# Who adds the second half of the up rows in the odd tiles of the expert gathers

## The chip, the cores and the metric

The kernel runs on one core of a Trainium2 chip. The metric is the device time of one execution in microseconds (us). The time that counts is the median of several executions without the profiler; the rows below come from one further execution with it.

## What is computed

Two transformer blocks on 256 tokens of width 1024, all in float32. The first block has two layers, which also carry 256 context tokens. Each block ends its layers with a PEER layer: every token picks 128 experts (8 heads x 16) out of 16384 by product keys, and each expert is one row of a table `peer_down` and one row of a table `peer_up`. The reference, cut to that layer:

```python
def one(args):
    hh, ee, gg = args            # 128 tokens x 1024, 128 experts each, 128 gates each
    a = jnp.einsum("tkd,td->tk", peer_down[ee], hh, preferred_element_type=jnp.float32)
    act = (gg * jax.nn.gelu(a)).astype(hh.dtype)
    return jnp.einsum("tk,tkd->td", act, peer_up[ee])
```

For each token this is 128 dot products with gathered down rows, then a weighted sum of 128 gathered up rows.

## The kernel before

**Gathers.** A tile is 128 tokens, one per partition. A unit is one expert slot of a tile: an indirect DMA brings, for each of the 128 tokens, the 1024-wide down row of its k-th expert, and later another brings the up row. Each is 128 x 1024 float32, 512 KB. There are three gathers: the first over four tiles (the two x tiles, then the two context tiles of layer 0), the second over two tiles (layer 1), the third over two tiles (the second block, tables `peer_u` and `peer_v`). That is 8 tiles of 128 units.

**Steps of a gather.** `gather` exists once per engine and all five are walked with the same step number s. At step s:

- GpSimd (`Pool.gather`, `fetch`, L2998) issues the down row of unit s and the up row of unit s - 18 (`LAG`). It has five buffers for down rows and five for up rows, and waits (`freed`) until the unit that last used a buffer is done with it. In the last 18 steps, when no down rows are left, up rows use all ten buffers.
- VectorE (`Vector.gather`) makes the dot product of the down row (one `stt` over 128x1024 with accumulation, L876), and every 16 units multiplies gelu outputs by the gates.
- ScalarE makes the gelu of 16 dot products, and for each unit the diagonal matrix `K.dg` of its 128 weights (four buffers).
- TensorE (`Tensor.gather`, `mm`, L1651) multiplies that diagonal with the up row and accumulates in PSUM: columns 0 to 511 in `K.ap`, columns 512 to 1023 in `K.av`.

**Who adds what.** TensorE always adds the left half. The right half goes by the tile's number n within its gather: in even tiles TensorE adds it too, in odd tiles VectorE does, with `stt(K.av, src, w, K.av, ...)` over 128x512, one per unit. The odd tiles are tiles 1 and 3 of the first gather and tile 1 of the second and third: 4 of 8. The counts `halves`, `shared` and the semaphore `up_vector` tell GpSimd and the DMA queue of SyncE when VectorE is done with a buffer; `up_tensor` tells it for TensorE. After unit 127 `fold` scales both halves and adds them to the residual.

**Background.** `weave` lets each engine interleave the steps of a gather with the units of other stages in a fixed program order. Beside the first gather run the queries, the whole context branch of layer 0 (attention, gates, projection, its queries) and the start of layer 1; beside the second, the remaining queries, then the norm and seven weight blocks of the second block's input projection; beside the third, the remaining queries alone. When the background of a gather is used up, its steps follow one another without anything between. Between the gathers are stages without gathered rows, which wait for the fold of the last tile.

**Reading instructions.** One `matmul` of the code on float32 operands is two MATMULs (and two LDWEIGHTS) in the trace. `arena` is all of SBUF, `ps` all of PSUM.

Of the kernel before, what the change touches and what calls it, by code (L numbers as in the profile page):

```python
# [12 lines left out]
M, AD, SU = ALU.mult, ALU.add, ALU.subtract  # L13
# [9 lines left out]
def const_tables():  # L23
# [11 lines left out]

    a = 2.0 * np.pi * ((t[:, None] * t[None, :]) % 256) / 256.0
    c["cos"] = halves(np.cos(a) / 16.0)
    c["sin"] = halves(np.sin(a) / 16.0)
    pool = np.zeros((4, 256, 256))
    for g, w in enumerate(WINDOWS):  # L40
        lo, hi = np.clip(t - w // 2, 0, 256), np.clip(t - w // 2 + w, 0, 256)
        for u in range(256):
            pool[g, lo[u]:hi[u], u] = 1.0 / (hi[u] - lo[u])
        pool[g] -= np.eye(256)
    c["pool"] = np.stack([halves(p) for p in pool], 1)
    freq = np.float32(10000.0) ** (-np.arange(0, 16, 2, dtype=np.float32) / np.float32(16))
    ang = np.stack([(t // 64)[:, None] * freq, (t % 64)[:, None] * freq], 1).astype(np.float32)
# [36 lines left out]
GK = 16  # L84
LAG = GK + 2
NEXT = 128
# [47 lines left out]
class Walk:  # L134
# [150 lines left out]

    def halves(self, u):

        return self.shared + sum(min(max(0, u - n * NEXT), NEXT) for n in (1, 3))

    def units_of(self, n):  # L290
        for _ in range(n):
# [192 lines left out]
    def gather(self, tiles, tables, gelu, rows):  # L484
        total = NEXT * len(tiles)
        for s in range(total + LAG):
            yield (tiles[s // NEXT], s % NEXT // 32) if s < total and s % 32 == 0 else None
        self.base += total
        self.shared += total // 2

    def down_place(self, s):

# [363 lines left out]
class Vector(Walk):  # L856
# [451 lines left out]
    def gather(self, tiles, tables, gelu, rows):  # L1308

        K, S = self.K, self.S  # L1310
        base, total = self.base, NEXT * len(tiles)
        for s in range(total + LAG):
            n, k = divmod(s, NEXT)
            yield (tiles[n], k // 32) if s < total and k % 32 == 0 else None
            if s < total:
                c = base + s
                if k == 0:
                    self.wait_ge(*self.next(S.row_in_psum))
                d, there = self.down_place(s)
                self.wait_ge(*there)  # L1320
                self.stt(d, d, 1.0, K.HP, M, M, inc=self.inc(S.down), free=True, accum=K.AA[n % 2][:, k:k + 1])
            if s >= GK + 1 and (s - 1) % GK == 0 and s - 1 <= total:
                n_, g = divmod((s - 1) // GK - 1, NEXT // GK)
                ks = slice(GK * g, GK * g + GK)
                self.wait_ge(*self.next(S.activated))
                w = K.AW[n_ % 2]
                self.tt(w[:, ks], w[:, ks], K.GT[:, tiles[n_], ks], M, inc=self.inc(S.weighted), free=True)
                self.weighted = self.own()
            u = s - LAG
            if u >= 0:  # L1330
                n, k = divmod(u, NEXT)
                c = base + u
                w = K.AW[n % 2][:, k:k + 1]
                buf, there = self.up_place(u, total)
                if n % 2:
                    self.wait_ge(*there)
                    if k % GK == 0:
                        self.wait_ge(*self.weighted)
                src = buf[:, 512:1024]
                if n % 2 and self.halves(u):  # L1340
                    self.wait_ge(S.up_vector, self.halves(u))
                if n % 2 == 0:
                    pass
                elif k == 0:
                    self.wait_ge(S.tile_done, c // NEXT)
                    self.ts(K.av, src, w, None, M, None, inc=self.inc(S.up_vector), free=True)
                else:
                    self.stt(K.av, src, w, K.av, M, AD, inc=self.inc(S.up_vector), free=True)
                if k == NEXT - GK:
                    gate = self.row()  # L1350
                if k == NEXT - 1:
                    self.fold(tiles[n], c, *gate)
        self.base += total
        self.shared += total // 2
        self.gathers += 1

    def fold(self, t, c, n0, gr, g_in):
# [288 lines left out]
class Tensor(Walk):  # L1646
# [436 lines left out]
    def gather(self, tiles, tables, gelu, rows):  # L2083

        K, S = self.K, self.S
        base, total = self.base, NEXT * len(tiles)
        for s in range(total + LAG):
            n, k = divmod(s, NEXT)
            yield (tiles[n], k // 32) if s < total and k % 32 == 0 else None
            u = s - LAG  # L2090
            if u >= 0:
                n, k = divmod(u, NEXT)
                c = base + u
                self.wait_ge(S.diagonal, c + 1)
                buf, there = self.up_place(u, total)
                self.wait_ge(*there)
                if k == 0 and c:
                    self.wait_ge(S.sum_read, c // NEXT)
                ins = self.mm(K.ap, K.dg[c % 4], buf[:, 0:512], k == 0, k == NEXT - 1)
                if n % 2 == 0:  # L2100
                    ins = self.mm(K.av, K.dg[c % 4], buf[:, 512:1024], k == 0, k == NEXT - 1)
                ins.then_inc(*self.inc(S.up_tensor))
        self.base += total
        self.gathers += 1
# [822 lines left out]
class Pool(Walk):  # L2927
# [25 lines left out]
    def gather(self, tiles, tables, gelu, rows):  # L2953

        K, S = self.K, self.S
        base, total = self.base, NEXT * len(tiles)
        down, up = tables
        for s in range(total + LAG):
            n, k = divmod(s, NEXT)
            yield (tiles[n], k // 32) if s < total and k % 32 == 0 else None  # L2960
            if s < total:
                c = base + s
                if k in self.K.routed_at[tiles[n]]:
                    self.wait_ge(*self.next(S.routed))
                if s >= ND:
                    self.wait_ge(S.down, c - ND + 1)
                elif base:
                    self.freed(0, total)
                o, there = self.down_place(s)
                self.fetch(o, down, K.EI[:, tiles[n], k:k + 1], there[0])  # L2970
            u = s - LAG
            if u >= 0:
                n, k = divmod(u, NEXT)
                c = base + u
                i = u - (total - LAG)
                if i < 0:
                    self.freed(max(0, u - NU + 1), total)
                elif i >= ND + NU:
                    self.freed(u - ND - NU + 1, total)
                elif i % 2 == 0:  # L2980
                    self.freed(total - LAG + i // 2 - NU + 1, total)
                else:
                    self.wait_ge(S.down, base + total + i // 2 - ND + 1)
                o, there = self.up_place(u, total)
                self.fetch(o, up, K.EI[:, tiles[n], k:k + 1], there[0])
        self.base += total
        self.shared += total // 2
        self.gathers += 1

    def freed(self, n, total):  # L2990
# [6 lines left out]
    def fetch(self, o, table, idx, there):  # L2997
        self.e.indirect_dma_start(out=o, out_offset=None, in_=table,  # L2998
                                  in_offset=bass.IndirectOffsetOnAxis(ap=idx.bitcast(U32), axis=0)).then_inc(there, 16)


class Sync(Walk):

    def fetch(self, s, f, src):

        if s.n > 1:
            self.wait_ge(*self.K.marks["w", s.i, s.n - 1])
        if s.i == 2 and self.halves_in:
            self.wait_ge(*self.K.marks["sums", self.halves_in])
        if s.i == 2 and self.base:  # L3010
            self.wait_ge(self.S.down, self.base)
            self.wait_ge(self.S.up_tensor, self.base)
            self.wait_ge(self.S.up_vector, self.shared)
        self.e.dma_start(f(s.ap), src).then_inc(self.S.w[s.i], 16)

    def block(self, src, c0, n, slot=None):
# [355 lines left out]
```

## Time and profile before

| | |
|---|---|
| median of 3 executions (range) | 4314.2 us (4313.2 to 4322.02) |
| the profiled execution | 4326.06 us |
| its span, first to last instruction | 4324.2 us |
| mean granted TensorE clock | 0.860 |
| TensorE matmul busy | 3383.3 us, 78% |
| VectorE busy | 2578.8 us, 60% |
| ScalarE busy | 826.9 us, 19% |
| GpSimd busy | 2037.9 us, 47% |
| moved by DMA | 1330.31 MB, mean 308 GB/s |

The busy shares are means over stages that differ much. What an engine's work costs has to be read stage by stage: the stretches between 470 and 2066 us, 2275 and 3034 us, and 3629 and 4324 us are the three gathers.

### The profile page before, as it was taken

What the parts mean: (1) busy time and instruction counts of PE and PEld (TensorE: products, weight loads), DVE (VectorE), ACT (ScalarE), POOL (GpSimd) and SP (SyncE); (2) the same over time, 40 slices, a digit from 0 to 9 for tenths busy, and PEclk for the clock granted to TensorE, in tenths of its full rate; (3) what the DMA queues carried; (4) which work ended last, traced back from release to release, by engine and by line L of the source; (5) the groups of instructions that cost most, each with busy time, mean ns of one, the idle gap of its engine ahead of it and who ended that gap; (6) DMA issues with size and microseconds to landing.
All of it is one profiled execution on the core that took longest, in us unless ns stands there. A gap on an engine that the chain in (4) does not pass through costs nothing.

```text
span 4324.2 us, 36003 instructions
## 1 busy us (share of the span) xinstructions
PE 3383.3 (78%) x11238; PEld 1718.3 (40%) x11238; DVE 2578.8 (60%) x5492; ACT 826.9 (19%) x1942; POOL 2037.9 (47%) x2148
## 2 busy tenths in 40 slices
PE   6879687988678689977688866767758886987777
PEld 2348452456334246511345422212336654432111
DVE  1321768566687853677347775577454336785776
ACT  1220111322111122211211111111132111111111
POOL 0110466655466745676106765566000002777775
PEclk9889899999879999956898998866868998999656
DMA  6563799999999979999749999999300006999999
GB/s 220 199 244 146 276 391 366 382 372 404 368 398 374 385 279 356 399 409 409 286 148 388 392 390 362 392 406 409 112 0 1 1 33 234 387 408 393 409 409 369
DMA packets 380788, 1330.31 MB, mean 308 GB/s; under 512 B 39500, under 2 KB 44876, under 8 KB 377016
## 3 DMA queue, kind: packets, MB, share of 16 engines
q0 software_dynamic: 313344, 1141.10, 68.1%
q1 hardware_dynamic: 61104, 164.18, 10.2%
q10 hardware_dynamic: 6152, 22.74, 1.4%
q8 instruction: 93, 1.52, 0.1%
q14 instruction: 95, 0.78, 0.0%
HBM read 1326.69 MB, written 1.17 MB: 307 GB/s over the span
## 4 chain that ended last, share of the span: by engine, by line
PE 19%; DMA 14%; DVE 8%; POOL 5%; issue 4%; ACT 2%; ACTq 0%; DVEq 0%; POOLq 0%
PE ps L1651 18%; DMA arena<-in_peer_up,arena 6%; POOL arena L2998 5%; DMA arena<-in_peer_v,arena 4%; DVE arena L863 3%; DVE arena L876 2%; ACT arena L2404 2%; DMA arena<-in_ada_w 1%; DMA arena<-in_peer_u,arena 1%; DMA arena<-in_peer_down,arena 1%; PE ps L1657 1%; DVE arena L884 0%; DVE arena L1242 0%; DVE arena L1247 0%; DVE arena L1258 0%
## 5 line engine op out<-in xcount | busy, mean ns | idle before, releaser
L1651 PE MATMUL ps<-arena 128*128 128x512 f32 (+9 forms) x10500 | 3272.0, 493 | 747.4 <-DMA arena<-in_peer_up,arena 290.2
L1651 PEld LDWEIGHTS ps<-arena 128*128 128x128 f32 (+4 forms) x10500 | 1622.3, 198 | 2324.5 <-issue 1291.5
L876 DVE SCALAR_TENSOR_TENSOR arena<-arena,ps 128x1024 f32<-128x1024 f32 x1024 | 1240.0, 1216 | 443.2 <-DMA arena<-in_peer_down,arena 293.0
L2998 POOL DMA_INDIRECT arena<-in_peer_down,arena x768 | 746.2, 972 | 691.1 <-DVE arena L880 266.1
L2998 POOL DMA_INDIRECT arena<-in_peer_up,arena x768 | 734.3, 956 | 434.9 <-PE ps L1651 267.0
L2404 ACT ACTIVATE arena<-arena 128x128 f32<-128x128 f32 (+3 forms) x1245 | 447.1, 385 | 1872.6 <-PE ps L1651 971.9
L2998 POOL DMA_INDIRECT arena<-in_peer_u,arena x256 | 249.4, 974 | 700.1 <-DVE arena L880 605.9
L876 DVE SCALAR_TENSOR_TENSOR ps<-arena,ps 128x512 f32<-128x512 f32 x508 | 383.1, 754 | 96.8 <-DMA arena<-in_peer_up,arena 69.8
L2404 ACT ACTIVATE arena<-ps 128x512 f32<-128x512 f32 (+5 forms) x357 | 192.6, 539 | 1133.3 <-PE ps L1651 792.5
L863 DVE TENSOR_TENSOR arena<-ps,arena 128x512 f32<-128x512 f32 (+3 forms) x192 | 131.3, 684 | 312.7 <-PE ps L1651 273.6
L2998 POOL DMA_INDIRECT arena<-in_peer_v,arena x256 | 241.6, 944 | 93.7 <-PE ps L1651 45.5
L1657 PE MATMUL ps<-arena 128*128 128x128 f32 (+2 forms) x738 | 137.0, 325 | 187.5 <-DVE arena L863 117.7
L863 DVE TENSOR_TENSOR arena<-arena 128x512 f32<-128x512 f32 (+8 forms) x404 | 247.8, 613 | 43.9 <-ACT arena L2404 20.8
L863 DVE TENSOR_TENSOR arena<-arena,ps 128x256 f32<-128x256 f32 (+1 forms) x134 | 73.0, 545 | 309.3 <-PE ps L1651 285.4
L1657 PEld LDWEIGHTS ps<-arena 128*128 128x128 f32 (+2 forms) x738 | 100.7, 161 | 274.6 <-issue 158.3
L880 DVE COPY arena<-ps 128x512 f32<-128x512 f32 (+5 forms) x69 | 39.6, 574 | 208.0 <-PE ps L1651 162.2
L2404 ACT ACTIVATE arena<-ps,arena 128x256 f32<-128x256 f32 (+2 forms) x140 | 71.1, 508 | 410.6 <-PE ps L1651 371.8
L2944 POOL DMA_DIRECT2D arena<-in_w_mod x40 | 30.6, 765 | 234.8 <-PE ps L1651 172.4
L2404 ACT ACT_TABLE_LOAD x86 | 110.3, 1283 | 69.7 <-DVE arena L863 29.9
L876 DVE DVE_READ_ACCUMULATOR arena<-arena,ps 128x1 f32 x1024 | 84.7, 83 | 0.0
L884 DVE TENSOR_REDUCE arena<-ps 128x1 f32<-128x512 f32 (+2 forms) x50 | 30.3, 606 | 86.1 <-PE ps L1651 85.9
L1237 DVE MAX8 arena<-ps 128x8 f32<-128x128 f32 x128 | 28.6, 287 | 80.1 <-PE ps L1651 79.5
(34 smaller groups left out, 565.2 us busy)
## 6 DMA issues: line engine op xcount, KB each, us to landing
arena<-in_w_mod POOLq DMA_DIRECT2D x40, 1024.0 KB, 5.7
arena<-in_gate_blocks SPq DMA_DIRECT2D x16, 2048.0 KB, 10.5
arena<-in_w_in SPq DMA_DIRECT2D x14, 2048.0 KB, 13.3
arena<-in_w_pq SPq DMA_DIRECT2D x13, 2048.0 KB, 18.0
arena<-in_ada_w POOLq DMA_DIRECT2D x24, 1024.0 KB, 6.2
arena<-in_w_out SPq DMA_DIRECT2D x8, 2048.0 KB, 10.9
arena<-in_gate_blocks SPq DMA_DIRECT2D x8, 1792.0 KB, 10.2
arena<-mod_scratch ACTq DMA_DIRECT2D x26, 512.0 KB, 9.3
```

Of the source, the lines that this page charges most:

```text
L863: self.e.tensor_tensor(o, a, b, op).then_inc(*(inc or self.inc(self.S.vec)))
L876: self.e.scalar_tensor_tensor(o, a, s, b, op0, op1, accum_out=accum).then_inc(*(inc or self.inc(self.S.vec)))
L880: self.e.tensor_copy(o, a).then_inc(*(inc or self.inc(self.S.vec)))
L884: self.e.tensor_reduce(o, a, AX, op).then_inc(*(inc or self.inc(self.S.vec)))
L1237: e.max(v[j][:, 0:8], src[j]).then_inc(*self.inc(S.vec))
L1651: return self.e.matmul(o, l, r, start=start, stop=stop)
L1657: ins = self.e.transpose(o, x, self.K.ident)
L2404: self.e.activation(o, i, f, bias=bias, scale=scale, accum_out=accum).then_inc(*(inc or self.inc(self.S.act)))
L2944: self.e.dma_start(K.wbuf[2][:, 2048 * half:2048 * half + 2048].rearrange("p (k n) -> p k n", n=512), rows[:, 4 * half:4 * half + 4, :]).t ...
L2998: self.e.indirect_dma_start(out=o, out_offset=None, in_=table, in_offset=bass.IndirectOffsetOnAxis(ap=idx.bitcast(U32), axis=0)).then_inc( ...
```

## The change

VectorE no longer adds to `K.av`. TensorE adds both halves in all eight tiles. With that the count of VectorE's halves becomes zero, and the waits on `up_vector` in GpSimd's `freed` and in SyncE's `fetch` go. Dot products, weights, folds and all of the background stay where they are in each engine's order.

```diff
@@ Walk
     def halves(self, u):
-        return self.shared + sum(min(max(0, u - n * NEXT), NEXT) for n in (1, 3))
+        return 0
@@ Vector.gather
             if u >= 0:
                 n, k = divmod(u, NEXT)
                 c = base + u
-                w = K.AW[n % 2][:, k:k + 1]
-                buf, there = self.up_place(u, total)
-                if n % 2:
-                    self.wait_ge(*there)
-                    if k % GK == 0:
-                        self.wait_ge(*self.weighted)
-                src = buf[:, 512:1024]
-                if n % 2 and self.halves(u):
-                    self.wait_ge(S.up_vector, self.halves(u))
-                if n % 2 == 0:
-                    pass
-                elif k == 0:
-                    self.wait_ge(S.tile_done, c // NEXT)
-                    self.ts(K.av, src, w, None, M, None, inc=self.inc(S.up_vector), free=True)
-                else:
-                    self.stt(K.av, src, w, K.av, M, AD, inc=self.inc(S.up_vector), free=True)
                 if k == NEXT - GK:
                     gate = self.row()
@@ Tensor.gather
                 ins = self.mm(K.ap, K.dg[c % 4], buf[:, 0:512], k == 0, k == NEXT - 1)
-                if n % 2 == 0:
-                    ins = self.mm(K.av, K.dg[c % 4], buf[:, 512:1024], k == 0, k == NEXT - 1)
+                ins = self.mm(K.av, K.dg[c % 4], buf[:, 512:1024], k == 0, k == NEXT - 1)
                 ins.then_inc(*self.inc(S.up_tensor))
@@ Sync.fetch
             self.wait_ge(self.S.down, self.base)
             self.wait_ge(self.S.up_tensor, self.base)
-            self.wait_ge(self.S.up_vector, self.shared)
```

The first place is TensorE where tile 1 of the first gather begins, amid the gates of the context branch (the 128x256 rows); the 128x512 rows are those of the gather, counted here once per `matmul` of the code. Before:

```order
270 L1651 MATMUL ps<-arena 128x256 x8
271 L1651 MATMUL ps<-arena 128x512 x2
272 L1651 MATMUL ps<-arena 128x256 x4
273 L1651 MATMUL ps<-arena 128x512
274 L1651 MATMUL ps<-arena 128x256 x8
275 L1651 MATMUL ps<-arena 128x512
```

The same place after (the line is 18 lines further up in that file):

```order
270 L1633 MATMUL ps<-arena 128x256 x8
271 L1633 MATMUL ps<-arena 128x512 x4
272 L1633 MATMUL ps<-arena 128x256 x4
273 L1633 MATMUL ps<-arena 128x512 x2
274 L1633 MATMUL ps<-arena 128x256 x8
275 L1633 MATMUL ps<-arena 128x512 x2
```

Between the same pieces of background stand twice as many matmuls of the gather.

The second place is VectorE at the same point: the 128x1024 rows are dot products, the 128x512 ones the right halves, the rest are gates. Before:

```order
495 L876 SCALAR_TENSOR_TENSOR arena<-arena,ps 128x1024
496 L876 SCALAR_TENSOR_TENSOR ps<-arena,ps 128x512
497 L876 SCALAR_TENSOR_TENSOR arena<-arena,ps 128x1024
498 L876 SCALAR_TENSOR_TENSOR ps<-arena,ps 128x512
499 L863 TENSOR_TENSOR arena<-arena,ps 128x256
500 L863 TENSOR_TENSOR arena<-arena 128x256
```

After:

```order
492 L875 SCALAR_TENSOR_TENSOR arena<-arena,ps 128x1024 x2
493 L862 TENSOR_TENSOR arena<-arena,ps 128x256
494 L862 TENSOR_TENSOR arena<-arena 128x256
495 L875 SCALAR_TENSOR_TENSOR arena<-arena,ps 128x1024 x3
```

The dot products follow one another; nothing has taken the place of the halves.

The third place is the end of the third gather on VectorE, where no down rows are left. Before:

```order
2633 L876 SCALAR_TENSOR_TENSOR ps<-arena,ps 128x512 x2
2634 L863 TENSOR_TENSOR arena<-arena 128x16
2635 L876 SCALAR_TENSOR_TENSOR ps<-arena,ps 128x512 x17
2636 L863 TENSOR_TENSOR arena<-ps,arena 128x512
2637 L863 TENSOR_TENSOR arena<-arena 128x512
```

After:

```order
1802 L875 SCALAR_TENSOR_TENSOR arena<-arena,ps 128x1024 x14
1803 L862 TENSOR_TENSOR arena<-arena 128x16
1804 L862 TENSOR_TENSOR arena<-ps,arena 128x512
1805 L862 TENSOR_TENSOR arena<-arena 128x512
```

After the last weights (128x16) VectorE has only the fold left, and waits for TensorE alone. On TensorE the last row of the gather goes from `128x512 x252` to `128x512 x380`, 128 matmuls more.

## Rows read from the trace of the kernel before

**Rows 1.** Busy time of the four odd tiles; the first line names the columns.
```profile
core 0: us, PE busy (x) PEld busy (x) DVE busy (x) ACT busy (x) POOL busy (x), PEclk, DMA share, GB/s
895.00:1308.00 413.00, 328.50 (x1033) 196.25 (x1032) 293.52 (x579) 82.38 (x202) 236.00 (x251) 0.89 0.98 385
1751.00:2066.00 315.00, 243.90 (x451) 92.64 (x450) 229.12 (x362) 56.22 (x147) 213.15 (x227) 0.71 1.01 403
2690.00:3034.00 344.00, 251.62 (x372) 80.31 (x370) 228.54 (x352) 53.92 (x143) 212.39 (x226) 0.70 0.97 383
4014.00:4324.00 310.00, 226.67 (x252) 58.18 (x252) 231.76 (x356) 48.52 (x130) 213.33 (x227) 0.61 0.99 396
```

**Rows 2.** The same view, third gather without background: even tile, then odd.
```profile
3920.00:4000.00 80.00, 59.60 (x123) 20.71 (x122) 37.13 (x63) 13.35 (x34) 60.17 (x65) 1.00 1.03 409
4040.00:4280.00 240.00, 179.31 (x187) 44.47 (x186) 184.94 (x285) 36.69 (x99) 174.79 (x186) 0.57 1.03 409
```

**Rows 3.** Timeline, even tile: start, duration, instruction, [idle before it <- releaser].
```profile
3980.82 1.96 PE L1651 MATMUL ps<-arena 128*128 128x512 f32 x4 [0.60 <-DMA arena<-in_peer_v,arena]
...
3983.40 1.96 PE L1651 MATMUL ps<-arena 128*128 128x512 f32 x4 [0.61 <-DMA arena<-in_peer_v,arena]
```

**Rows 4.** Timeline, odd tile.
```profile
4266.12 0.75 DVE L876 SCALAR_TENSOR_TENSOR ps<-arena,ps 128x512 f32<-128x512 f32 x1
4266.23 2.04 PE L1651 MATMUL ps<-arena 128*128 128x512 f32 x2 [0.52 <-ACT arena L2404]
...
4268.79 2.04 PE L1651 MATMUL ps<-arena 128*128 128x512 f32 x2 [0.52 <-ACT arena L2404]
```

**Rows 5.** Timeline of TensorE, a dense run outside the gathers.
```profile
3591.31 7.15 PE L1651 MATMUL ps<-arena 128*128 128x512 f32 x16 [0.94 <-ACT arena L2404]
```

**Rows 6.** Busy time by stretch, where background runs beside odd tiles.
```profile
895.00:1140.00 245.00, 214.09 (x721) 137.79 (x720) 155.97 (x273) 45.93 (x113) 136.38 (x145) 0.97 1.00 394
1140.00:1180.00 40.00, 18.62 (x63) 11.35 (x64) 26.95 (x45) 10.61 (x22) 17.61 (x19) 0.70 0.82 307
1180.00:1308.00 128.00, 95.79 (x251) 47.10 (x249) 110.60 (x263) 25.84 (x67) 82.01 (x88) 0.79 1.01 391
1751.00:1828.00 77.00, 70.67 (x252) 47.13 (x250) 51.56 (x89) 17.64 (x44) 47.82 (x52) 0.98 1.02 409
2690.00:2740.00 50.00, 40.87 (x88) 17.38 (x86) 25.15 (x41) 9.11 (x21) 23.81 (x26) 0.88 0.76 285
2740.00:2860.00 120.00, 80.59 (x132) 28.70 (x132) 75.00 (x116) 15.98 (x46) 71.14 (x76) 0.73 1.03 403
```

**Rows 7.** Groups by form, 895 to 1140 us, VectorE's halves: count, busy, mean ns, idle before.
```profile
L876 DVE SCALAR_TENSOR_TENSOR ps<-arena,ps 128x512 f32<-128x512 f32 x73 | 54.9, 752 | 5.2 <-DMA arena<-in_peer_up,arena 4.7
```

**Rows 8.** Waits, 895 to 1140 us: total us, times, longest.
```profile
DVE arena L863 <- PE ps L1651: 69.2, 27, 6.6
POOL arena L2998 <- DVE arena L876: 49.2, 26, 8.8
...
PE ps L1651 <- DMA arena<-in_peer_up,arena: 23.1, 14, 3.5
```

**Rows 9.** Busy time, an even tile (tile 2) beside gates of layer 1.
```profile
1640.00:1740.00 100.00, 98.17 (x344) 63.28 (x343) 38.52 (x72) 20.51 (x50) 51.81 (x56) 1.00 0.97 375
```

**Rows 10.** Timeline, the ends of the three gathers.
```profile
2037.57 5.08 PE L1651 MATMUL ps<-arena 128*128 128x512 f32 x6 [0.51 <-DMA arena<-in_peer_up,arena]
...
2065.70 1.10 PE L1651 MATMUL ps<-arena 128*128 128x512 f32 x2 [0.17 <-DMA arena<-in_peer_up,arena]
...
3008.78 3.75 PE L1651 MATMUL ps<-arena 128*128 128x512 f32 x4 [1.47 <-DMA arena<-in_peer_up,arena]
...
3033.05 1.10 PE L1651 MATMUL ps<-arena 128*128 128x512 f32 x2 [0.18 <-DMA arena<-in_peer_up,arena]
...
4291.85 2.04 PE L1651 MATMUL ps<-arena 128*128 128x512 f32 x2 [1.47 <-DMA arena<-in_peer_v,arena]
...
4317.11 1.10 PE L1651 MATMUL ps<-arena 128*128 128x512 f32 x2 [0.17 <-DMA arena<-in_peer_v,arena]
```

More of the change, by code:

```diff
@@ L488, in gather @@
         self.base += total
-        self.shared += total // 2
     def down_place(self, s):
@@ L1353, in gather @@
         self.base += total
-        self.shared += total // 2
         self.gathers += 1
@@ L2986, in gather @@
         self.base += total
-        self.shared += total // 2
         self.gathers += 1
```

## The prediction, made before the changed kernel was run

> **What bounds the kernel now.** I read first the busy time of the four odd tiles, since only they change [rows 1]. In all four the DMA engines are all but full (share 0.97 to 1.01, 383 to 403 GB/s), and TensorE's busy time does not tell by itself whether there is room: the clock column says 0.61 to 0.89, so some of that time is slow matmuls, not many.
>
> Next I read the same view inside the third gather where no background runs [rows 2]. An even tile (TensorE adds both halves) and an odd one (VectorE adds the right half) move the same 409 GB/s at the same share, 1.03. There the transfers set the pace, whoever adds. The timelines say how fast: the starts of two neighbouring units lie 3983.40 - 3980.82 = 2.58 us apart in the even tile, and 4268.79 - 4266.23 = 2.56 us in the odd one [rows 3, 4]. They also say what room there is. In the even tile a whole row is 4 MATMULs in 1.96 us with 0.61 us of idle time before it. In the odd tile the 2 MATMULs of a half row take 2.04 us, more than four do in the even tile: the granted clock is 0.57 there, mostly the lower level of 1.2 GHz, against 1.00 (2.4 GHz) in the even tile [rows 2].
>
> Then the stretches with background [rows 6]. From 895 to 1140 us TensorE is busy 214.09 of 245 us at clock 0.97, and from 1751 to 1828 us 70.67 of 77 at 0.98. That is nearly full, with fast matmuls. Here the DMA engines and TensorE are level, and TensorE has little to spare.
>
> **What a unit costs.** 16 MATMULs in a row take 7.15 us [rows 5] and 4 take 1.96 [rows 3]; the difference gives (7.15 - 1.96) / 12 = 0.4325 us for one when they are dense. So the right half adds 2 x 0.4325 = 0.865 us of TensorE per unit, and a whole row needs 1.73 us dense, plus 0.23 us until the last result is out. VectorE loses 0.752 us per unit [rows 7]. Over the four tiles, 512 units: TensorE gains 443 us of work, VectorE loses 385. The rest goes by where that lies.
>
> **Without background: nothing.** Of the three last tiles [rows 1] this is what the stretches of [rows 6] and the 27 to 30 us of each end leave: about 208, 147 and 276 us. A whole row at full clock takes 1.96 us and the next one is due after 2.56. Even tiles do just this, at the DMA engines' pace [rows 2, 3]. The waits on `up_vector` that go cost nothing here for the same reason. VectorE's relief is worth nothing: it waits for rows.
>
> **With background.** Units in a stretch are half of GpSimd's instructions there, since each unit has two indirect DMAs [rows 6].
>
> - 895 to 1140: 73 units. TensorE's need is 214.1 + 73 x 0.865 = 277.2 us. At clock 0.97 some 6% of its time was at half speed; full speed gives back about 6, so 271 us in a stretch of 245. With not a moment idle that is +26. If today's 30.9 us of idle time stay, it is +63. Which is nearer? An even tile beside gates shows TensorE busy 98.17 of 100 us [rows 9]: with whole rows the idle time goes. 271 / 0.98 = 276, or +31; this stretch has stage changes too, so I take **+33** (26 to 63). TensorE idles now mostly for up rows (23.1 us [rows 8]); a longer pass over each unit gives these time to land.
> - 1140 to 1180: 9.5 units, 18.6 + 8.2 = 26.8 us of need in 40. More than half of the stretch is idle, so the stall stays what it is; the catching up behind it gets slower. **+3** (0 to 8).
> - 1180 to 1308: 44 units, 95.8 + 38.1 = 133.9 us. But the clock was 0.79, so some 42% of the busy time was at half speed; at full speed about 20 us come back: 114 of 128. It fits on the whole, not at every block of background. VectorE is at 110.6 of 128 here and loses 33, so a gain can't be excluded; DMA at 391 against a ceiling of 409 GB/s caps it at 128 x 18 / 409 = 5.6. **+3** (-6 to 18).
> - 1751 to 1828: 26 units, 70.7 + 22.5 - 1.4 (clock) = 91.8 us, or 93 with 2% idle, in 77. **+16** (14 to 22).
> - 2690 to 2740: 13 units, 40.9 + 11.2 - 4.9 = 47.2 us in 50, in blocks. **+3** (0 to 11).
> - 2740 to 2860: 38 units, 80.6 + 32.9 - 21.8 = 91.7 in 120 at DMA share 1.03. **0** (0 to 5).
>
> **The ends of the gathers.** The last 19 units have up rows only: 2 + 17 halves follow VectorE's last dot product in its order. One transfer per unit instead of two, so the rows come twice as fast: from 4291.85 to 4317.11 us TensorE starts 18 further units, 1.40 us each [rows 10]. A whole row needs 1.73. TensorE becomes the bound: 19 x 1.73 + 0.23 = 33.1 us from the first. The third gather's last matmul then ends at 4325.0 instead of 4317.11 + 1.10 = 4318.2 (+6.8); the second's at 3041.9 instead of 3034.15 (+7.7), the first's at 2070.7 instead of 2066.8 (+3.9). Ten buffers lie ahead of TensorE here, and it comes from a steady run at full clock, so I see nothing that hides or adds. **+18** (15 to 25). The fold waits for TensorE then as now, and what follows a gather waits for the fold.
>
> **The sum.** 33 + 3 + 3 + 16 + 3 + 0 + 18 = **+76 us**, ends at +49 and +152. Against the profiled execution, 4326.06 us, that is 4402. The median of before, 4314.2, lies 11.9 us below that execution; I carry the difference over: **4390 us**, 1.8% slower.
>
> **Rivals.**
>
> *VectorE's relief pays in tile 1.* VectorE runs in order: it waits 69.2 us for gates from TensorE, then works off dot products and halves in turn, and GpSimd waits 49.2 us for dot products to free buffers [rows 8]. Without 54.9 us of halves [rows 7] it catches up sooner. If that chain, not TensorE's work, sets the pace, tile 1 stays as it is, and 16 + 3 + 18 = +37 remain: 4351. Against it: 271 us of work don't fit into 245.
>
> *Faster.* The same chain in full: tile 1 falls to the DMA engines' limit, 413 x (1 - 385 / 409) = -24 us [rows 1], tile 3 loses nothing, and the ends cost their lower 15: -9, 4305 us. It decides from the point where TensorE needs less than 245 / 73 = 3.36 us per unit from 895 to 1140. It needs 271 / 73 = 3.71.
>
> *The idle time stays.* TensorE's idle time comes from the chain of the first rival (a block of background delays VectorE's dot product, this GpSimd, this the up row). If a longer block only delays it more, the upper ends of the stretches hold: 63 + 8 + 18 + 22 + 11 + 18 = +140, 4454 us. Against it stands the even tile at 98% [rows 9].
>
> *The clock stays low.* The odd tiles' long stretches without background run at 0.57. At 1.2 GHz a whole row takes 3.46 us, 0.90 more than the 2.56 between units: (208 + 147 + 276) / 2.56 = 246 units, +221 us beside the 76: 4611. Against it: the even tile has the same waits between its rows and stands at 1.00 throughout [rows 2]. [...]
>
> **How the numbers follow.** Forecast 0.66; first rival 0.12; idle time stays 0.12; faster 0.05; low clock 0.04; no effect 0.01. The forecast alone spans 4363 (sum +49) to about 4430. The first rival belongs in the range, and so does the lower part of the third; the top at 4445 and the bottom at 4345 leave out the rest, about 0.2. A measurement of this kernel tells 0.2% (8.6 us) from no change. Slower by more: 0.92; within it 0.03; faster by more 0.05.
>
> **What would show it right or wrong.** In the profile after: (1) tile 1 of the first gather takes about 450 us instead of 413, tile 3 some 335 instead of 315; (2) in the first's early stretch TensorE is busy over 95% at clock 1.00, and DMA falls well below 394 GB/s; (3) in the long stretches without background units still start 2.56 us apart, at clock 1.00, with whole rows of 1.96 us; (4) at each gather's end units start 1.73 us apart. If (1) fails with (2) true, TensorE's blocks held less work than I read. If (3) shows 3.4 us, the clock decides. If TensorE in (2) stays at 87% and the tile is longer all the same, the idle time is not slack.

## The result and the profile after

| | before | after |
|---|---|---|
| median of 6 executions each (range) | 4323.73 us (4313.2 to 4326.18) | 4380.33 us (4377.41 to 4383.48) |
| span of the profiled execution | 4324.2 us | 4379.0 us |
| mean granted TensorE clock | 0.860 | 0.942 |

The ratio is 1.0137, with a 95% interval of 1.0124 to 1.015: 1.4% slower, as forecast in direction, and 10 us short of the forecast 4390. The profiled spans differ by 54.8 us, and the sum of the prediction was 76: the forecast is nearer than its sum, which is taken up below.

The page of the kernel after: span, busy time and share of each engine, then the granted clock in 40 slices, then the chain that ended last by engine.
```profile
span 4379.0 us, 36594 instructions
...
PE 3546.5 (81%) x12262; PEld 1858.0 (42%) x12262; DVE 2205.2 (50%) x4980; ACT 827.6 (19%) x1942; POOL 2031.7 (46%) x2148
...
PEclk9999899999999989999898998999868998999999
...
PE 47%; DMA 23%; DVE 15%; POOL 8%; issue 5%; ACT 3%; ACTq 0%; DVEq 0%; POOLq 0%
```
VectorE lost 374 us of work. TensorE has 1024 MATMULs more, two for each of 512 units, yet is busy only 163 us longer, because the old ones got faster. None of this says why the kernel is slower. The page shows a relieved engine and a higher clock.

**Where the time went.** The background stages have the same instructions in both kernels, so the same place of the program can be found in both traces. The table gives, for such places, how much later it comes after the change. A place "unit N" or "tile N begins" (but for tile 1) is the start of GpSimd's issue of that up row, which lies some units ahead of TensorE; the others are instructions of VectorE or ScalarE.

| place in the program | before, us | after, us | delay | added since the place above |
|---|---|---|---|---|
| tile 1 begins, beside the gates | 892.3 | 890.7 | -1.6 | |
| in the gates | 1094.4 | 1114.2 | 19.8 | **+21.4** |
| gates end | 1141.8 | 1166.0 | 24.2 | +4.4 |
| after the stall | 1170.8 | 1192.5 | 21.7 | -2.5 |
| unit 16 of tile 2 | 1350.7 | 1378.1 | 27.4 | +5.7 |
| tile 3 begins | 1733.4 | 1761.4 | 28.0 | +0.6 |
| unit 32 of tile 3 | 1831.6 | 1871.8 | 40.1 | **+12.1** |
| unit 112 of tile 3 | 2031.7 | 2071.7 | 40.0 | 0 |
| first gather ended | 2069.8 | 2114.3 | 44.4 | +4.4 |
| unit 112 of the second gather's odd tile | 3002.4 | 3045.3 | 43.0 | -1.4 |
| second gather ended | 3037.2 | 3086.7 | 49.6 | +6.6 |
| unit 112 of the third gather's odd tile | 4286.5 | 4334.6 | 48.1 | -1.5 |
| end of the span | 4324.2 | 4379.0 | 54.8 | +6.7 |

Three kinds of place make the whole delay: where TensorE has gates of the background beside it (25.8 and 12.1), the rest of tile 1 behind the stall (5.7, the row "unit 16 of tile 2"), and the three ends (17.7). The small terms left over add up to -6.4 us, 2.5 of them in the stall.

Busy time by stretch of the kernel before, between the places of the table; columns as in [rows 1].
```profile
892.30:1094.40 202.10, 178.12 (x638) 123.59 (x638) 133.13 (x233) 41.23 (x100) 117.08 (x125) 0.96 0.99 393
1094.40:1141.80 47.40, 38.60 (x88) 16.39 (x88) 27.31 (x46) 4.70 (x13) 21.46 (x24) 0.99 1.03 401
1170.80:1350.70 179.90, 142.98 (x395) 75.13 (x396) 144.49 (x342) 32.51 (x86) 115.25 (x122) 0.83 1.01 395
1561.20:1733.40 172.20, 161.67 (x527) 94.52 (x526) 76.30 (x166) 43.25 (x109) 90.60 (x96) 0.98 0.92 343
1733.40:1831.60 98.20, 90.19 (x319) 60.05 (x318) 66.84 (x116) 22.82 (x53) 60.36 (x64) 0.98 1.01 403
```
The same view of the kernel after. The first four stretches are the same places as the first, second, third and last above; the last two lie in the odd tiles of the first and the third gather, where no background runs.
```profile
890.70:1114.20 223.50, 222.47 (x764) 146.35 (x764) 89.20 (x171) 41.21 (x100) 116.19 (x124) 0.99 0.95 362
1114.20:1166.00 51.80, 48.46 (x112) 21.03 (x112) 19.35 (x34) 4.69 (x13) 20.49 (x22) 1.00 0.91 331
1192.50:1378.10 185.60, 165.69 (x501) 91.60 (x500) 112.36 (x294) 33.75 (x90) 117.09 (x125) 0.98 1.00 385
1761.40:1871.80 110.40, 110.40 (x379) 71.51 (x378) 48.76 (x90) 23.43 (x55) 59.95 (x65) 1.00 0.95 359
1882.00:2076.00 194.00, 147.19 (x303) 50.90 (x301) 92.82 (x155) 29.26 (x78) 142.52 (x153) 1.00 1.03 409
4090.00:4330.00 240.00, 182.66 (x374) 63.26 (x374) 115.68 (x194) 37.09 (x100) 175.97 (x189) 1.00 1.03 409
```
Beside the gates TensorE is now busy 222.47 of 223.5 us, and at the start of tile 3 all of 110.4. The DMA engines fall from 393 to 362 GB/s, and from 403 to 359. In the last two rows there is no background: 409 GB/s, in the third gather as before, with the clock at 1.00 instead of 0.57 there [rows 2].

The waits of the same stretch show the change of roles. Before, 892.3 to 1094.4 us: who waits for whom, total us, times, longest.
```profile
DVE arena L863 <- PE ps L1651: 57.0, 24, 6.6
...
POOL arena L2998 <- DVE arena L876: 31.4, 23, 2.4
POOL arena L2998 <- PE ps L1651: 24.8, 17, 3.9
...
PE ps L1651 <- DMA arena<-in_peer_up,arena: 21.5, 13, 3.5
```
After, 890.7 to 1114.2 us:
```profile
DVE arena L862 <- PE ps L1633: 133.7, 24, 10.1
POOL arena L2978 <- DVE arena L875: 46.3, 24, 2.5
POOL arena L2978 <- PE ps L1633: 34.5, 27, 6.0
```
TensorE's waits for up rows are gone. The others wait for TensorE: VectorE 133.7 us instead of 57.0, GpSimd 34.5 instead of 24.8, and for VectorE, which is held up itself, 46.3 instead of 31.4. What VectorE was spared (44 us of busy time here) it now spends waiting. The chain that ended last says the same in one piece, kernel after: start, duration, what.
```profile
899.39 212.63 PE ps L1633 x740
```

TensorE's timeline in the third gather's odd tile, the kernel after: two rows beside no background, then the end.
```profile
4149.93 1.96 PE L1633 MATMUL ps<-arena 128*128 128x512 f32 x4 [0.61 <-DMA arena<-in_peer_v,arena]
4152.47 1.95 PE L1633 MATMUL ps<-arena 128*128 128x512 f32 x4 [0.58 <-ACT arena L2385]
...
4340.03 32.91 PE L1633 MATMUL ps<-arena 128*128 128x512 f32 x76 [0.61 <-DMA arena<-in_peer_v,arena]
```
The two starts lie 2.54 us apart, about as close as before [rows 3, 4]. At the end 76 MATMULs, 19 whole rows, run without a gap for 32.91 us; the prediction had 33.1. Before, this end took 4317.11 + 1.10 - 4291.85 = 26.36 us [rows 10].

### The profile page after: what moved, and what is told of

Its sections match the earlier page's. It is cut to its first block, busy times and chain, and to the rows that moved or that the text cites. A ratio compares the mean times of both kernels' runs of the same rounds, so it can differ in the third digit from the quotient of the medians.

```text
span 4379.0 us, 36594 instructions
## 1 busy us (share of the span) xinstructions
PE 3546.5 (81%) x12262; PEld 1858.0 (42%) x12262; DVE 2205.2 (50%) x4980; ACT 827.6 (19%) x1942; POOL 2031.7 (46%) x2148
## 4 chain that ended last, share of the span: by engine, by line
PE 47%; DMA 23%; DVE 15%; POOL 8%; issue 5%; ACT 3%; ACTq 0%; DVEq 0%; POOLq 0%
PE ps L1633 45%; DMA arena<-in_peer_up,arena 11%; POOL arena L2978 8%; DVE arena L862 5%; DVE arena L875 5%; DMA arena<-in_peer_v,arena 4%; DMA arena<-in_peer_down,arena 3%; ACT arena L2385 2%; PE ps L1639 1%; DMA arena<-in_w_mod 1%; DMA arena<-in_ada_w 1%; DMA arena<-in_peer_u,arena 1%; DVE arena L883 1%; DVE arena L1246 1%; DMA arena<-mod_scratch 1%
## 5 line engine op out<-in xcount | busy, mean ns | idle before, releaser
L1633 PE MATMUL ps<-arena 128*128 128x512 f32 (+7 forms) x11524 | 3438.8, 478 | 643.9 <-DMA arena<-in_peer_up,arena 245.7
L1633 PEld LDWEIGHTS ps<-arena 128*128 128x128 f32 (+3 forms) x11524 | 1764.8, 191 | 2247.5 <-issue 1415.9
L2925 POOL DMA_DIRECT2D arena<-in_ada_w x24 | 18.7, 779 | 119.7 <-PE ps L1633 90.1
```

Of the source, the lines that this page charges most:

```text
L1633: return self.e.matmul(o, l, r, start=start, stop=stop)
L2925: self.e.dma_start(K.wbuf[2][:, 2048 * half:2048 * half + 2048].rearrange("p (k n) -> p k n", n=512), rows[:, 4 * half:4 * half + 4, :]).t ...
```

## The experiments

All are the kernel before with one table, dummy and extra with more beside it: for each gather and each of its tiles the first unit whose right half VectorE adds. 0 is the whole tile (an odd tile before), 128 none. The table shown here is the kernel before itself. Only the main lines of each edit are shown.

```diff
+BY_VECTOR = [[128, 0, 128, 0], [128, 0], [128, 0]]
@@ Walk.halves
+        firsts = BY_VECTOR[self.gathers]
+        return self.shared + sum(max(0, min(u - n * NEXT, NEXT) - k0) for n, k0 in enumerate(firsts))
@@ Vector.gather
+                k0 = BY_VECTOR[self.gathers][n]
+                if k >= k0:
                     self.wait_ge(*there)
+                    if k == k0 and k:
+                        self.wait_ge(S.up_tensor, c)
@@ Tensor.gather
+                if k < k0:
+                    ins = self.mm(K.av, K.dg[c % 4], buf[:, 512:1024], k == 0, k == k0 - 1)
```

The **theory** that the runs test: TensorE's own work in the places where it is the last to be done (beside the gates, at the ends), and nothing else, makes the loss. The chief rival: TensorE's share costs the same everywhere, or VectorE's relief pays a part back. The first four kernels ran on one chip (before there: 4318.3 us, 4311.48 to 4327.36), the last four on another (before: 4324.08 us, 4313.3 to 4331.6). Ratios are against the kernel before on the same chip; the kernel after was measured apart from both. A difference between such medians is good to some 6 us only, as the three medians of before show (4318.3, 4323.73, 4324.08).

### dummy: the load of VectorE kept, its result unused

TensorE adds both halves, as after the change; VectorE makes its 512 halves all the same, into a scratch buffer, and GpSimd and SyncE wait for them as before.
```diff
-                    self.stt(K.av, src, w, K.av, M, AD, inc=self.inc(S.up_vector), free=True)
+                    self.stt(K.tpb, src, w, K.tpb, M, AD, inc=self.inc(S.up_vector), free=True)
-                if n % 2 == 0:
-                    ins = self.mm(K.av, K.dg[c % 4], buf[:, 512:1024], k == 0, k == NEXT - 1)
+                ins = self.mm(K.av, K.dg[c % 4], buf[:, 512:1024], k == 0, k == NEXT - 1)
```


> TensorE adds both halves in all tiles, as in the changed kernel, but VectorE still does its 512 multiply-adds over 128x512 in the odd tiles, into a scratch area of SBUF that nobody reads, and GpSimd waits for them as before. So TensorE has the added work and VectorE keeps its load. Theory (only TensorE's added time matters, VectorE's relief is worth nothing): the same time as the changed kernel, 4380 us within 8, that is 55 to 60 us over the kernel before. Rival (the relief pays part of the price back, which is why the loss was 57 us and not the 76 predicted): clearly slower than the changed kernel, 4390 to 4400 us, with the difference in the stretches of tile 1 of the first gather.

Measured: 4390.27 us (4379.0 to 4392.3), ratio 1.0158 (1.0133 to 1.0182). That is 2 us above what the theory allowed and at the foot of the rival's 4390 to 4400. Its interval overlaps that of the kernel after (1.0124 to 1.015), so the medians alone do not decide; the traces say more. Busy time of the two stretches, kernel dummy:
```profile
890.80:1114.60 223.80, 222.17 (x764) 146.07 (x764) 131.44 (x233) 41.23 (x100) 122.90 (x125) 0.99 0.95 362
...
1195.50:1384.50 189.00, 166.52 (x496) 91.41 (x495) 145.43 (x345) 33.60 (x89) 123.85 (x124) 0.97 1.00 380
```
Beside the gates 42 us of VectorE more or less make 0.3 us of difference (223.80 against 223.50). There the relief is worth nothing. In the second stretch, from the stall over the rest of tile 1 to the start of tile 2, it is worth 3.4 us (189.00 against 185.60), and VectorE had been busy 144.49 of 179.9 us there before. Another 3 come up just ahead of it, in the last gates and the stall, so that the delay at unit 16 of tile 2 is 33.8 us instead of 27.4. At the end of the span it is 64.3 instead of 54.8 (span 4388.6 us against 4379.0).

So the theory holds where the main loss arises, beside the gates, and fails behind them: in the second half of tile 1 VectorE has a say, and the rival is right. VectorE's relief pays back 6 us there, and some 10 of 64 over the whole kernel, as far as one trace of each can tell.

### ends: the last 19 units given back to VectorE

```diff
+BY_VECTOR = [[128, 128, 128, 109], [128, 109], [128, 109]]
```


> The changed kernel, but in the last 19 units of each gather (from unit 109 of its last tile) VectorE adds the right half again, onto what TensorE has summed up to there. Theory (each end costs because a whole row takes TensorE 1.73 us where rows arrive every 1.3 to 1.5 us): 4.4 + 6.6 + 6.5 = 17.5 us less than the changed kernel, about 4363 us, and the ends 1.28 us per unit again. Rival (the ends cost nothing of their own, the end of a gather is late only because its tile was): the same as the changed kernel, 4380.

Measured: 4364.02 us (4356.09 to 4368.69), ratio 1.0108 (1.0087 to 1.0128), 16 us below the kernel after against the 17.5 expected. TensorE's timeline in the last end of this kernel, the first and the last start and two in the middle:
```profile
4322.68 1.10 PE L1657 MATMUL ps<-arena 128*128 128x512 f32 x2 [0.62 <-DMA arena<-in_peer_v,arena]
...
4329.41 1.10 PE L1657 MATMUL ps<-arena 128*128 128x512 f32 x2 [0.50 <-ACT arena L2411]
4331.64 1.10 PE L1657 MATMUL ps<-arena 128*128 128x512 f32 x2 [1.13 <-DMA arena<-in_peer_v,arena]
...
4346.99 1.10 PE L1657 MATMUL ps<-arena 128*128 128x512 f32 x2 [0.17 <-DMA arena<-in_peer_v,arena]
```
18 intervals take 24.31 us, 1.35 each instead of 1.73: 1.28 us, the pace of the transfers, but for the two that end at the starts in the middle. From the start of unit 109 to the end of the last unit the three ends take 4.0, 6.6 and 6.6 us less than in the kernel after, together 17.2. The two spans lie further apart (4354.1 against 4379.0); 6 us of that arise between the second and the third gather, where both run the same instructions.

### g1_whole: whole rows in the first gather alone

```diff
+BY_VECTOR = [[128] * 4, [128, 0], [128, 0]]
```


> Only the first gather is changed: TensorE adds both halves in its four tiles; the odd tiles of the second and third gather are as before. Theory (the price lies where background work of TensorE runs beside the odd tile, and at the ends): tile 1 +29, tile 3 +12, the end +4, together +45 us, 4364 to 4372 us; the second and third gather take as long as before. Rival (a general price of whole rows, by the clock or by buffers that come free later): about half of the 57 us, 4350, since half of the odd tiles are changed.

Measured: 4369.11 us (4367.28 to 4371.19), ratio 1.0115 (1.0095 to 1.0135). The delay reaches 42.4 us at unit 32 of tile 3, and then stays between 43 and 45 from the start of the second gather to the end. Two of the four odd tiles carry 50.8 us of the change's 57; for the other 256 units, ends included, some 6 are left (13 by the ends in the table of delays; the medians were not taken side by side). A price per unit that is the same everywhere would have given half (4350).

### vec_g1: VectorE adds the right half in all tiles of the first gather

```diff
+BY_VECTOR = [[0, 0, 0, 0], [128, 0], [128, 0]]
```


> The opposite of the change, in the first gather alone: VectorE adds the right half in all four of its tiles, TensorE only the left one; gathers two and three as before. Theory (beside background TensorE's time sets the pace, so each 0.7 to 0.87 us taken from it in tiles 0 and 2 counts until the DMA engines' 409 GB/s or VectorE bind): 20 to 35 us faster than before, 4285 to 4303 us, mostly in tile 2, where TensorE was busy 322 of 383 us and the DMA engines moved only 344 GB/s. Rival (VectorE, at 234 of 383 us there, delays its dot products behind 256 more halves and becomes the bound): no change or slower, 4320 to 4350.

Measured: 4350.84 us (4347.67 to 4357.33), ratio 1.0077 (1.0055 to 1.0098): slower, where the theory expected a gain. Busy time in tile 0 and the first part of tile 2, kernel vec_g1:
```profile
504.40:812.50 308.10, 190.93 (x534) 89.96 (x534) 275.19 (x696) 53.35 (x136) 184.03 (x193) 0.70 0.92 342
...
1367.80:1603.30 235.50, 138.45 (x267) 54.25 (x266) 199.21 (x496) 35.92 (x89) 126.76 (x128) 0.67 0.87 310
```
The same two stretches before:
```profile
503.40:788.10 284.70, 225.04 (x718) 110.27 (x719) 214.59 (x604) 53.54 (x136) 192.23 (x193) 0.94 0.97 373
...
1350.70:1561.20 210.50, 160.11 (x395) 70.49 (x394) 157.89 (x435) 35.94 (x89) 131.27 (x128) 0.93 0.91 345
```
Here VectorE comes near to full (275.19 of 308.1 us, 199.21 of 235.5), TensorE gets idler, and each stretch is 23 to 25 us longer. GpSimd's waits for VectorE's dot products in the first of them, before:
```profile
POOL arena L2998 <- DVE arena L876: 25.5, 30, 4.2
```
and in vec_g1:
```profile
POOL arena L3005 <- DVE arena L879: 66.1, 56, 5.2
```
So it is VectorE that holds the buffers back, as the rival had it. But from unit 80 of tile 2 on, the delay falls from 42.1 to 30.0 us, where the gates of layer 1 fill TensorE [rows 9]. Whether those 12 us are a gain or only lost time regained, this run does not say; t2_late does. The theory failed for the tile as a whole. The unit of decision is the stretch, not the tile.

### t2_late: VectorE takes over from unit 80 of tile 2

```diff
+BY_VECTOR = [[128, 0, 80, 0], [128, 0], [128, 0]]
```


> The kernel before with one thing changed: in tile 2 of the first gather, where TensorE adds both halves, VectorE takes the right half from unit 80 on. Background here are projections and gates, TensorE was busy 98 of 100 us, VectorE 39. Theory (TensorE's time is the bound here, and each half taken from it counts): 10 to 13 us faster than before, 4305 to 4308. Rival (the 12 us that the run with VectorE in all tiles won here were only lost time regained): within 3 us of before.

Measured: 4309.21 us (4307.24 to 4313.84), ratio 0.9968 (0.9955 to 0.9981): faster than before. The stretch, kernel t2_late:
```profile
1564.00:1728.00 164.00, 135.78 (x439) 82.25 (x438) 106.62 (x211) 43.12 (x109) 90.29 (x96) 0.90 0.94 353
```
It takes 164.0 instead of 172.2 us, TensorE 135.8 instead of 161.7. This is the change in reverse, in a place where TensorE is nearly full: the same effect with the other sign. The stretch itself gains 8.2 us, less than the 10 to 13 expected, so about 4 of vec_g1's 12 were probably lost time regained. The medians lie 15 us apart; of the trace's 13, another 4.6 lie between the second and the third gather, where the kernel is as before, and I put no cause to them.

### light: whole rows in the odd tiles of the second and third gather, but for the ends

```diff
+BY_VECTOR = [[128, 0, 128, 0], [128, 109], [128, 109]]
```


> The kernel before with one thing changed: in tile 1 of the second and third gather TensorE adds whole rows up to unit 108, VectorE the right half of the last 19 units. So whole rows where the DMA engines set the pace, and halves at the ends. Theory (whole rows cost nothing where a unit comes every 2.56 us): the same as before within 3 us, perhaps 1 to 3 us faster, since TensorE comes to the ends at full clock. Rival (whole rows have a price even there, by the clock or by buffers that come free later): 5 us or more slower than before.

Measured: 4312.62 us (4305.98 to 4321.0), ratio 0.9974 (0.9965 to 0.9983). 218 units have whole rows and cost nothing, though some 50 of them, in the second gather, run beside background: there TensorE had room [rows 6]. The long odd stretch of the third gather, kernel light:
```profile
4030.00:4270.00 240.00, 183.16 (x375) 63.31 (x374) 115.97 (x194) 37.07 (x100) 177.13 (x189) 1.00 1.03 409
```
It moves 409 GB/s, as in [rows 2]. The kernel is even 11 us faster, more than the 1 to 3 expected. In the profile it is 7.8, and 5.6 of these lie between the second and third gather, where this kernel has the same code as before, so I don't put a cause to it.

### extra: a third half row per unit of the odd tiles

The kernel after, with one matmul more per unit of the odd tiles, which adds zeros.
```diff
+BY_VECTOR = [[128] * 4, [128] * 2, [128] * 2]
+                    if n % 2:
+                        ins = self.mm(K.av, K.dg[c % 4], K.K0[:, 0:1].to_broadcast([128, 512]), False, k == k0 - 1)
```


> The changed kernel with a third matmul per unit in the odd tiles: the unit's diagonal times zeros, added to the right half's sum, so the result stays and TensorE's work per unit grows by another 0.865 us. It doubles the suspected cost. Theory (TensorE's time is what is paid beside background and at the ends): tile 1 of the first gather +90 us, tile 3 +22, the ends +49, the start of the second gather's odd tile +19; without background a unit then needs 3 x 0.865 = 2.6 us dense or 2.8 with the last result's delay, against 2.56 between units, so +10 to +66 over 246 units. In all 4560 to 4625 us. Rival (the price is only for the switch between the engines, buffers or waits, not for TensorE's time): below 4480.

Measured: 4554.09 us (4551.3 to 4561.52), ratio 1.0533 (1.0515 to 1.0551): far above the rival's 4480, and 6 us below the range of the theory. Busy time beside the gates and without background, kernel extra:
```profile
892.10:1168.30 276.20, 276.07 (x890) 170.31 (x890) 89.23 (x171) 41.21 (x100) 116.12 (x124) 0.99 0.83 294
...
4210.00:4450.00 240.00, 235.79 (x544) 102.93 (x543) 117.33 (x196) 37.81 (x98) 171.25 (x184) 0.99 1.02 406
```
Beside the gates the same 63 units take 276.2 instead of 223.5 us, 52.7 / 63 = 0.84 us per half row: close to the dense price of 0.865. GpSimd's waits for TensorE in this stretch:
```profile
POOL arena L3007 <- PE ps L1657: 78.5, 30, 7.0
```
From the start of tile 1 to unit 16 of tile 2 this kernel loses 90 us more than the kernel after, the start of tile 3 another 22, that of the second gather's odd tile 14 where 19 were expected, and the ends 14 to 16 each. Each long stretch without background loses only 3 or 4, 10 in all three, the least of the 10 to 66 expected: a row of three halves just fits (235.79 of 240 us busy, 406 GB/s). So the DMA engines hold the pace there until TensorE has nearly the 2.56 us of a unit to do.

### hybrid: each stretch by its bound

VectorE takes the right half where TensorE is full (last 24 units of tile 0, tile 1, from unit 80 of tile 2, tile 3, the ends); TensorE takes it where VectorE is loaded or the DMA engines set the pace.
```diff
+BY_VECTOR = [[104, 0, 80, 0], [128, 109], [128, 109]]
```


> The right half goes by where each engine has room. First gather: VectorE adds it in units 104 to 127 of tile 0, all of tile 1, units 80 to 127 of tile 2 and all of tile 3; in the odd tile of the second and third gather TensorE adds whole rows up to unit 108 and VectorE the last 19 halves. Theory (the run with VectorE in all four tiles lost 23 us in the first 100 units of tile 0 and 25 in units 16 to 80 of tile 2, but gained 12 in units 80 to 127 of tile 2 and 3 around the end of tile 0; the run with halves at the ends came 1 to 3 us below the kernel before at each end): 12 + 3 + 1 + 2 = 18 us faster than before, about 4300 us. Rival (the gain in tile 2 was only the recovery of what had been lost just before, as slack returns): within 5 us of before.

Measured: 4306.92 us (4298.7 to 4310.17), ratio 0.9959 (0.9943 to 0.9974), 17 us faster than before where 18 were expected, and 73 below the kernel after. It is less than the gains of t2_late (15) and light (11) together; its range overlaps both, so these runs do not say that it is better than either.

## Why the prediction was right, and where it was off

**The direction and the mechanism were right.** TensorE is the last where the background's gates run, VectorE's relief turns into waiting there, and stretches without background hide the whole row. **The nearness of the number is in part luck.** The forecast of 4390 took the median of three executions, 4314.2, 12 us below the profiled one; the median of six is 4323.73. The rise is 56.6 us where 75.8 were forecast. By the prediction's own steps:

| step | forecast | measured |
|---|---|---|
| tile 1 beside the gates (to 1140 us) | +33 | +25.8 |
| the stall (1140 to 1180) | +3 | -2.5 |
| the rest of tile 1 (to 1308) | +3 | +5.7 |
| start of tile 3 | +16 | +12.1 |
| second gather's background | +3 | within 1.4 of 0 |
| stretches without background | 0 | 0 |
| ends | 3.9, 7.7, 6.8 | 4.4, 6.6, 6.7 |
| sum | +76 | +54.8 |

(The stretches of the two columns differ by a few us at their borders. The measured terms add up to 58.8; the other -4.0 are -1.6 ahead of tile 1, +0.6 in tile 2, -1.4 in the second gather and -1.5 from its end to the third gather's last units, none of them with a cause that a run shows.)

**The term that was mis-sized is the 33.** From 892.3 to 1141.8 us TensorE was busy 178.12 + 38.60 = 216.7 us before and 222.47 + 48.46 = 270.9 after. That is 54.2 us for 75 half rows, 0.72 each. The prediction had 0.865, less 6 us from the clock, which makes 0.785, or 58.9 us. Of the 4.7 us between, 1.9 are the price itself, which extra measured at 0.84 instead of 0.865. For the rest I left out that the old time of a stretch with waits is not all work: each of the 13 waits for an up row in it ended a group of matmuls, with its 0.23 us until the last result is out. These are gone with the waits, 13 x 0.23 = 3 us by this estimate. That is my reading; no run isolates it. The idle time was over-sized too: 275.3 - 270.9 = 4.4 us were left, where I had 2% (5.5) and 2 for stage changes.

The start of tile 3 erred the same way. From 1733.4 to 1831.6 us it got 30 half rows more, and TensorE was busy 110.40 - 90.19 = 20.2 us longer, 0.67 each, where the prediction had (22.5 - 1.4) / 26 = 0.81; and no idle time was left, where it had 2%.

**The term put at nothing was VectorE's relief.** The stall gave 2.5 us back instead of costing 3. My bound there did not go below nothing, though VectorE loses halves in it as well. In dummy, without the relief, the rest of tile 1 loses 9.1 us (189.00 - 179.90) instead of 5.7, and the last gates and the stall 3 more. As a rival for tile 1 beside the gates the relief fell: 0.3 us. Over the whole kernel dummy's span is 9.6 us longer, so the relief hides some 10 us that the sum of 76 had not counted. By place, the 21 us between 76 and 54.8 are 7 beside the gates, 5.5 in the stall, 4 at tile 3, 3 beside the second gather's background, 1 at the ends and 4 of movement without a known cause, less some 3 that the rest of tile 1 cost more than forecast.

**A slip in the range.** With today's idle time kept, the prediction has +63 for the stretch from 895 us. With its own 271 us of work that is 271 + 30.9 - 245 = +57; the 6 us of the clock are left out. The forecast does not hang on it.

**The other rivals.** Idle time that stays: TensorE's waits for up rows went from 21.5 us to none. A low clock: 1.00 in both long stretches. The Trainium skill (TensorE: Matmul & The Clock Gate, "HAM oscillation — how this bites in real kernels") tells of a kernel whose groups of matmuls each start at the slow clock, behind waits for DMA of about 3 to 5 us that are longer than the groups. A whole row here waits 0.61 us behind 1.96 us of matmuls, at clock 1.00, so no run here puts whole rows to that test. Faster: falls with TensorE at 99.5% busy.

**The signs.** (1) From the start of tile 1 to unit 16 of tile 2 the added time is 29.0 us against 39 forecast, so tile 1 takes about 442 us and not 450; tile 3 adds 12.1 and 4.4 us to 315, some 331 against 335. (2) Busy 99.5%, clock 0.99 where 1.00 was said, 362 GB/s: as stated. (3) 2.54 us, 1.00, 1.96 us: as stated. (4) 32.91 / 19 = 1.73: as stated.

## What to carry to other kernels

Who should do a shared piece of work is decided stretch by stretch, by which engine is last there: one more half row on TensorE costs 0.84 us where it is full already (extra), 25.8 / 75 = 0.34 where it had some idle time left (beside the gates), and nothing where the transfers set the pace; where VectorE is loaded, it is VectorE's half that costs (vec_g1). To size a shift onto a nearly full engine, add the dense price of the new work and take off the idle time and what its present waits cost it (a slow clock, and probably the tails of its groups). A relieved engine counts where its own busy share is high: here it was worth nothing at 66% (133.13 of 202.1 us) and some us at 80% (144.49 of 179.9).

## What the runs showed of the hardware

- A **higher granted clock can go with a slower kernel.** Two MATMULs (1.10 us at full speed [rows 10]) every 2.56 us stand at clock 0.57 [rows 2]; four (1.96 us) every 2.54 stand at 1.00. Both move 409 GB/s. The mean rose from 0.860 to 0.942 as the time rose by 1.4%.
- A full TensorE slows the gathers by holding their buffers: 393, 362 and 294 GB/s with one, two and three half rows per unit beside the same gates, as GpSimd's waits for TensorE rise from 24.8 to 34.5 and 78.5 us.
- The third gather's odd tile at three half rows per unit still moves 406 GB/s (extra) with TensorE busy 235.79 of 240 us, which leaves the two nearly level.
- Stages that a kernel does not change still move by some us from trace to trace: from the end of the second gather to the first up row of the third, the same code took 0.3 us less than before in the kernel after, 5.6 less in light and 6.2 less in ends. Terms of 3 us can't be settled from one trace.
